# Rounded tokens first, rests behind them, in the first tile or chunk of each GEMM

### Which function is being tuned?

```python
def squared_relu_mlp(h, w1, w2):
    return jnp.square(jax.nn.relu(h @ w1)) @ w2

h = rmsnorm(x, norm_mlp[i])
x = x + squared_relu_mlp(h, mlp_w1[i], mlp_w2[i])
```

### What does the change do?

In the first tile of an up GEMM, per stream of tokens, TensorE first makes `wl*high` and `wh*high` for all eight `k`, each as soon as ScalarE has rounded that `k`, and then `wh*low` for all eight. In the first chunk of a down GEMM (of the first pass, where there are two) it makes all products with rounded tokens in all banks, and then those with the rests. All other tiles and chunks keep their order; the number of matmuls is the same.

```diff
@@ multiply_tiles
+                bank = banks[at % len(banks)][:, 0:high.shape[-1]]
+                if isinstance(n, int) and n == 0:
+                    for k in range(g.kt):
+                        pe.wait_ge(norm.rounded, norm.rounded_of(s, k))
+                        pe.matmul(bank, wl[:, k, :], high[:, k, :], start=k == 0, stop=False)
+                        pe.matmul(bank, wh[:, k, :], high[:, k, :], start=False, stop=False)
+                    for k in range(g.kt):
+                        pe.wait_ge(norm.parts_ready, s * KD + k + 1)
+                        last = pe.matmul(bank, wh[:, k, :], low[:, k, :], start=False, stop=k == g.kt - 1)
+                    continue
                 for k in range(g.kt):
-                    if isinstance(n, int) and n == 0:
-                        pe.wait_ge(norm.parts_ready, s * KD + k + 1)
-                    last = self.product(pe, banks[at % len(banks)][:, 0:high.shape[-1]], (wh[:, k, :], wl[:, k, :]),
-                                        (high[:, k, :], low[:, k, :]), k == 0, k == g.kt - 1)
+                    last = self.product(pe, bank, (wh[:, k, :], wl[:, k, :]), (high[:, k, :], low[:, k, :]), k == 0, k == g.kt - 1)
@@ LateNorm
+    def rounded_of(self, s, k):
+        return s * KD + (len(self.shifts) if s == len(self.streams) - 1 else 0) + k + 1
@@ residual_gemm_stage
                         wh, wl = core.parts(pe, g, n, at, KC)
+                        if first and not p:
+                            sums = [(core.ps[s * NT + t][:, 0:tokens], slice(t * P, (t + 1) * P), slice(lo, lo + tokens))
+                                    for t in range(NT) for s, ((src, x, tokens, gate), lo) in enumerate(zip(streams, starts))]
+                            pe.wait_ge(act_high, 1)
+                            for bank, outs, cols in sums:
+                                for kk in range(KC):
+                                    pe.matmul(bank, wl[:, kk, outs], high[:, 0, kk, cols], start=kk == 0, stop=False)
+                                    pe.matmul(bank, wh[:, kk, outs], high[:, 0, kk, cols], start=False, stop=False)
+                            pe.wait_ge(act_low, 1)
+                            for bank, outs, cols in sums:
+                                for kk in range(KC):
+                                    m = pe.matmul(bank, wh[:, kk, outs], low[:, 0, kk, cols], start=False, stop=False)
+                            m.then_inc(core.chunk_done, 1)
+                            return
                         pe.wait_ge(act_low, n + 1)
```

### What does the profiler show before the change?

The page is one execution under the profiler, slowest core; times in us unless marked ns, Lnnn a source line. Parts: engine busy times, 40 slices in busy tenths (PEclk is TensorE's granted clock), DMA queues, the critical chain, the costliest instruction groups (busy, mean ns, idle before and its releaser), DMA issues. The chain is left out here.

```text
span 3406.2 us, 55466 instructions
## 1 busy us (share of the span) xinstructions
PE 3156.1 (93%) x21670; PEld 2507.6 (74%) x21670; DVE 1629.8 (48%) x2395; ACT 1041.5 (31%) x1585; POOL 1089.0 (32%) x519
## 2 busy tenths in 40 slices
PE   7987788999999989999989899999999989899998
PEld 6855676787878767878668688888887333489987
DVE  6834543421131435311377656555555555467731
ACT  4422332212231623222231332222233334343322
POOL 3432112444434124444122022222232025534433
PEclk9978998999999989999699999999999879999999
DMA  4225334232223012222211111121111111122222
GB/s 137 92 90 173 120 127 155 86 99 86 99 89 116 32 57 88 93 88 96 99 46 53 55 56 62 63 66 62 55 62 50 42 47 41 31 87 87 93 85 86
DMA packets 79900, 277.03 MB, mean 81 GB/s; under 512 B 9388, under 2 KB 12268, under 8 KB 78859
## 3 DMA queue, kind: packets, MB, share of 16 engines
q1 hardware_dynamic: 79179, 274.35, 24.6%
q10 hardware_dynamic: 576, 0.62, 0.1%
HBM read 264.95 MB, written 2.12 MB: 78 GB/s over the span
## 5 line engine op out<-in xcount | busy, mean ns | idle before, releaser
L207 POOL TENSOR_TENSOR weights_low<-weight_ring,weights_high 128x1024 fp32r<-128x1024 f32 x359 | 888.9, 2476 | 1650.9 <-ACT weights_high L201 1650.9
L201 ACT ACTIVATE weights_high<-weight_ring 128x1024 fp32r<-128x1024 f32 x372 | 392.2, 1054 | 853.7 <-PE bank L266 843.4
L264 PE MATMUL bank<-ffn_in_high,weights_low 128*128 128x258 f32 (+2 forms) x1408 | 438.4, 311 | 10.6 <-DVE ffn_in_low L470 6.6
L266 PE MATMUL bank<-ffn_in_high,weights_high 128*128 128x258 f32 (+2 forms) x1408 | 437.7, 311 | 0.0
L265 PE MATMUL bank<-ffn_in_low,weights_high 128*128 128x258 f32 (+2 forms) x1408 | 437.4, 311 | 0.0
L264 PEld LDWEIGHTS bank<-ffn_in_high,weights_low 128*128 128x128 f32 x1408 | 266.7, 189 | 26.8 <-issue 7.1
L265 PEld LDWEIGHTS bank<-ffn_in_low,weights_high 128*128 128x128 f32 x1408 | 267.3, 190 | 14.8
L266 PEld LDWEIGHTS bank<-ffn_in_high,weights_high 128*128 128x128 f32 x1408 | 266.1, 189 | 14.2
L264 PE MATMUL bank<-mlp_down_high,weights_low 128*128 128x512 f32 x512 | 201.1, 393 | 8.0 <-DVE mlp_down_low L570 8.0
L264 PE MATMUL bank<-mlp_in_high,weights_low 128*128 128x512 f32 x512 | 202.5, 395 | 6.2 <-DVE mlp_in_low L470 6.2
L265 PE MATMUL bank<-mlp_in_low,weights_high 128*128 128x512 f32 x512 | 200.9, 392 | 0.0
(11 more groups left out here) (563 smaller groups left out, 6372.9 us busy)
## 6 DMA issues: line engine op xcount, KB each, us to landing
weight_ring<-in_mod SPq DMA_DIRECT2D x96, 512.0 KB, 4.4
weight_ring<-in_ffn_up SPq DMA_DIRECT2D x88, 512.0 KB, 3.5
weight_ring<-in_mlp_up SPq DMA_DIRECT2D x64, 512.0 KB, 3.4
weight_ring<-in_mlp_down SPq DMA_DIRECT2D x64, 512.0 KB, 3.4
weight_ring<-in_ffn_down SPq DMA_DIRECT2D x44, 512.0 KB, 3.4
weight_ring<-in_gdn_in SPq DMA_DIRECT2D x32, 512.0 KB, 3.4
weight_ring<-in_dswa_in SPq DMA_DIRECT2D x27, 512.0 KB, 3.5
weight_ring<-in_fh_in SPq DMA_DIRECT2D x16, 512.0 KB, 3.5
```

The source lines that it names most:

```text
L201: act.activation(self.high[:, (g.s0 + at) % SPLIT, 0:g.floats], raw, ACT.Copy).then_inc(self.high_ready, 1)
L207: pool.tensor_tensor(self.low[:, slot, 0:g.floats], self.ring[:, (g.c0 + at) % RING, 0:g.floats], self.high[:, slot, 0:g.floats], ALU.subt ...
L264: pe.matmul(bank, wl, ah, start=start, stop=False)
L266: return pe.matmul(bank, wh, ah, start=False, stop=stop)
```

### How long did it take before?

| what | value |
|---|---|
| time, median of 3 runs (lowest, highest) | 3413.66 us (3413.15, 3414.55) |
| profiled execution: its own time, its span | 3408.02 us, 3406.2 us |
| TensorE busy | 3156.1 us, 93% of the span |
| VectorE, ScalarE, GpSimd busy | 48%, 31%, 32% |
| mean granted TensorE clock | 0.951 |
| TensorE waiting at L264 for a rest of L470 (8 up GEMMs) | 49.6 us, 8 waits |
| TensorE waiting at L264 for a rest of L570 (8 down GEMMs) | 44.6 us, 8 waits |

### Faster or slower?

The edit hardly moved the run time (-0.33%).

The changed kernel takes 3399.39 us (median of 20 runs, 3391.1 to 3405.52); the kernel before, run beside it, 3410.64 us (20 runs, 3400.72 to 3417.57). The ratio is 0.9967, with a 95% interval of 0.9959 to 0.9975: 8.5 to 14.0 us faster, 11.3 us by the medians. The profiled execution took 3399.87 us.

The account below looks back on a forecast made before the run. TensorE was taken to bound the kernel (93% busy). Up GEMMs 6.4 us and down GEMMs 3.4, 4.0 and 1.8 us summed to 15.6 us saved; forecast 3398.5 us, range 3392 to 3406, chance of faster 0.87.

Parts of the forecast that it names:

- The first product need not wait for the tokens' rests: Heads of all 16 GEMMs: first products need only rounded tokens, which removes 15.6 us of some 94 us of such waits.
- Up GEMMs: 6.4 us: Heads of the eight up GEMMs: six save 0.87 us each, the last FFN's 0.6, the first GEMM 0.55.
- strongest way to lose: After the first product: the earlier start only moves the wait, for about 3412 us; chance of within 0.2% 0.11.
- Down GEMMs: 9.2 us: Heads of the eight down GEMMs: four save 0.85 us each, two 2.0, the GDN's and attention's outputs 0.9 each.
- The slow clock: Slow products at each GEMM's head: same clock rise means half the gain, 3406 us; a shorter gap would give more, unsized.

### Why was the prediction right, and where its sum was wrong?

The cause of the measured 11.3 us (ratio 0.9967, 0.9959 to 0.9975) is the down GEMMs alone. With the new order only there the kernel is just as fast (0.9970, 0.9960 to 0.9981), and with it only in the up GEMMs it is no faster at all (1.0009, 1.0000 to 1.0018). In a down GEMM the first product now runs beside VectorE's subtraction and not behind it. That is 8.6 us over eight stages, and TensorE's time at half clock fell from 37.0 to 31.6 us, worth 2.7 us more; the eight stages became 11.1 us shorter. The prediction, 15 us faster to 3398.5 us, had the direction right, and the time (3399.39 us measured). The forecast gain lies above the measured 8.5 to 14.0 us, and the time fits so closely in part by luck: it was counted from three runs of the kernel before (3413.66 us), and 20 runs of it beside the changed kernel gave 3410.64 us. The split of its sum was not right either: the up GEMMs gave nothing, and the down GEMMs more than it had summed.

- *The first product need not wait for the tokens' rests.* Right, and nearly to size: the prediction summed 15.6 us over 16 GEMMs, and the first products come 14.5 us earlier behind the first rounding. Its 0.77 us for a product is the busy time of the first one alone; the next ones follow every 0.43 us at half clock, so that two take 0.85 us, still more than the rounding's 0.63.
- *Up GEMMs: 6.4 us.* This is the step that failed. Their first products do come 5.9 us earlier, and nothing reaches the end of their stages: from the first rounding to the last product the first MLP's up GEMM takes 180.38 us before and after. The stage has a second chain that TensorE waits for. ScalarE rounds, then squares the tokens; VectorE makes the rests, then adds the squares; and TensorE needs their sum behind the second tile. That product comes 16.0 us behind the first rounding with either order, after a wait of 0.43 us before and 1.78 after. With two streams of tokens TensorE meets GpSimd's rest of the second tile's weights first. With the widest addition of the squares left out, the new order made the first MLP's and the window's stage 1.4 us shorter each, for the earlier start and less time at half clock now reached the end. With half of the rest of the second tile's weights left out as well, it took some 6 us off the whole kernel and made three of the four two-stream stages 0.6 to 1.7 us shorter (1.1 of the 1.7 is a shorter time at half clock). The prediction had nearly this as its strongest way to lose ("only moves the wait to the second tile's weights or to a drain"), without the sum of the squares and with too small a chance: seven of the eight up GEMMs gained 0.2 us at most or lost, and the GDN's 0.2 us are less than it varies by itself.
- *A cost put at nothing.* The sum has no term for a stage that becomes longer. The last FFN's up GEMM became 3.0 us longer in all three profiles that had the new order with whole weights' rests. Its wait for the second tile's weights grew from 1.69 to 1.94 us, the granted clock fell to half behind it, and everything up to the next drain was late. With half of that rest (and the widest addition of squares) left out the wait was 0.86 us with the new order, the clock did not fall behind it, and the stage was as long as with the old order and the same parts left out (261.31 and 261.29 us).
- *Down GEMMs: 9.2 us.* The mechanism was right. The first products gave 8.6 us and the stages 11.1, the rest being clock. The size was too high for the GDN's and the attention's outputs, 0.63 and 0.64 us and not 0.9, for there the weights' rest is ready last. The prediction also misread a row there: the first subtraction took 2.32 us, and the 2.85 us that it put down to it are the second one's. The SBUF page of the Trainium skill ("SBUF — State Buffer", section "SBUF: two separate sides") says that a VectorE operation with two SBUF inputs and a GpSimd operation that reads SBUF exclude each other, and the later one waits; this trace agrees, where the subtraction took 2.86 us at most beside GpSimd's and 0.69 us elsewhere.
- *The slow clock: an earlier start may earn half, or a shorter gap may keep the clock up.* The second was seen: the down stages had 37.0 us at half clock before, and 31.6 and 30.0 us in the two profiles with their new order, worth 2.7 and 3.5 us. It was seen in the up GEMMs too: the two MLPs' and the window's had 12.2 to 15.6 us at half clock together in the four profiles with the old order there and 6.7 to 6.8 in the four with the new one, and with all squares added the wait for their sum took that back. That the shorter idle time is the reason fits, but was not tried by itself.

The Trainium skill ("TensorE: Matmul & The Clock Gate", section "HAM oscillation — how this bites in real kernels") says that waits between tiles can send TensorE's clock down again and again, by the example of waits longer than these. The last FFN's up GEMM agrees in kind: the clock fell twice more, behind waits of 1.94 and 1.97 us, and the mean granted clock over its first 30 us was 0.94 before and 0.83 after.

### What carries over to other kernels?

A wait at the head of a stage is worth its length only if no second chain meets TensorE further on: measure from the stage's first input to a product some tiles later, and see whether its distance is the same in every variant. Here a sum of squares 16.0 us into the stage took back the 0.8 us of the earlier start, and what the clock gave, to the hundredth in the MLPs' stages and to 0.2 us in the window's. The stages without such a meeting point became 0.2 to 2.8 us shorter, 11.1 us in all. And try the halves of a change that repeats at many places apart: here one half was the whole gain and the other gave nothing, or a small loss.

### What did the hardware show that was not expected?

- An earlier start can cost more than it gives: a wait of 1.93 or 1.94 us in place of 1.69 was followed by half clock, 0.40 us a product in place of 0.28, and the stage ended 3.0 us later, in three of three profiles with the longer wait and in none of the three with 1.69 or 1.70 us. That its length alone decides is not shown, and one wait speaks against it: later in the same stage, with the old order and the widest addition of squares left out, TensorE waited 1.96 us for a drain and the clock stayed up.
- Eight stage heads whose idle time shrank by 0.6 to 2.0 us had 5 to 7 us less at half clock in all, and not the same stages in each run.
- Three single-stream up GEMMs, whose idle time ahead of the first product shrank from 3.1 to 2.3 us, had 5 to 9 us less at half clock in all, in four profiles against four.
